# A hybrid trunk layer with 16 routed experts: the last expert's outputs dealt by one-hot products, the last norm folded, the first down product split

**Profile.** One profiled execution on the slowest core, in us unless ns is written; L12 is line 12 of the kernel. 1 busy time (PEld: TensorE's weight loads), 2 busy tenths in 40 slices (PEclk: granted clock), 3 DMA queues, 4 the chain that ended last, 5 costly groups with the idle time before them and its releaser, 6 DMA issues.

```text
span 946.4 us, 14702 instructions
## 1 busy us (share of the span) xinstructions
PE 880.4 (93%) x5287; PEld 764.5 (81%) x5287; DVE 591.9 (63%) x757; ACT 447.0 (47%) x652; POOL 111.3 (12%) x169
## 2 busy tenths in 40 slices
PE   5999999989899999999999997999999999982898
PEld 4878888878799999999878885888888888871686
DVE  5476445875344443333535676989989989974752
ACT  5412443333233232222421355888888888873431
POOL 3435620000000000000001050000000000004300
PEclk9999999999999999999999997999999999996799
DMA  8024794120454745632300399999999999995311
GB/s 314 1 90 123 203 299 125 46 79 12 126 168 150 222 157 161 200 95 90 110 23 1 149 349 350 411 411 412 411 411 413 411 411 413 411 349 190 100 45 56
DMA packets 97074, 201.09 MB, mean 212 GB/s; under 512 B 6670, under 2 KB 44206, under 8 KB 97024
## 3 DMA queue, kind: packets, MB, share of 16 engines
q1 hardware_dynamic: 88384, 170.32, 49.4%
q0 software_dynamic: 8640, 30.09, 9.4%
HBM read 173.08 MB, written 27.30 MB: 212 GB/s over the span
## 4 chain that ended last, share of the span: by engine, by line
PE 85%; DVE 5%; DMA 3%; issue 2%; POOL 2%; ACT 2%; SPq 0%; POOLq 0%; ACTq 0%; DVEq 0%
PE bank L451 25%; PE bank L453 24%; PE bank L452 24%; PE bank L1712 2%; PE bank L1879 2%; PE bank L2058 2%; PE bank L1826 1%; POOL moe_rows L756 1%; PE bank L1921 1%; DMA x<-in_x_prompt 1%; PE bank L1895 1%; DMA moe_rows<-h,slotm 1%; DVE wlo L407 1%; PE bank L2082 1%; PE bank L1839 1%
## 5 line engine op out<-in xcount | busy, mean ns | idle before, releaser
L407 DVE TENSOR_TENSOR wlo<-raw,whi 128x1024 fp32r<-128x1024 f32 (+1 forms) x266 | 309.1, 1189 | 124.8 <-ACT whi L403 120.4
L403 ACT ACTIVATE whi<-raw 128x1024 fp32r<-128x1024 f32 (+1 forms) x266 | 269.7, 1033 | 149.9 <-PE bank L453 137.0
L451 PE MATMUL bank<-hh,whi 128*128 128x320 f32 x448 | 142.3, 318 | 0.0
L452 PE MATMUL bank<-hh,wlo 128*128 128x320 f32 x448 | 138.7, 310 | 0.0
L453 PE MATMUL bank<-hl,whi 128*128 128x320 f32 x448 | 138.7, 309 | 0.0
L451 PE MATMUL bank<-whi,hh 128*128 128x512 f32 x280 | 114.8, 410 | 7.6 <-DVE hl L1162 5.3
L452 PE MATMUL bank<-whi,hl 128*128 128x512 f32 x280 | 111.7, 399 | 0.0
L453 PE MATMUL bank<-wlo,hh 128*128 128x512 f32 x280 | 111.6, 399 | 0.0
L451 PE MATMUL bank<-whi,xh 128*128 128x512 f32 x256 | 102.4, 400 | 1.5 <-issue 1.5
L453 PE MATMUL bank<-wlo,xh 128*128 128x512 f32 x256 | 100.8, 394 | 0.0
L452 PE MATMUL bank<-whi,xl 128*128 128x512 f32 x256 | 100.6, 393 | 0.0
(11 more groups left out here) (251 smaller groups left out, 1305.7 us busy)
## 6 DMA issues: line engine op xcount, KB each, us to landing
raw<-in_w_exp_gate SPq DMA_DIRECT2D x64, 512.0 KB, 9.3
raw<-in_w_exp_up SPq DMA_DIRECT2D x64, 512.0 KB, 10.6
raw<-in_w_exp_down SPq DMA_DIRECT2D x64, 512.0 KB, 10.2
raw<-in_w_in SPq DMA_DIRECT2D x40, 512.0 KB, 6.3
moe_rows<-zero POOLq DMA_DIRECT2D x16, 512.0 KB, 13.1
kc<-in_cache_k SPq DMA_DIRECT2D x16, 512.0 KB, 5.0
vc<-in_cache_v SPq DMA_DIRECT2D x8, 1024.0 KB, 5.2
moe_out<-y POOLq DMA_DIRECT2D x16, 512.0 KB, 7.0
```

What stands on the lines that cost most here:

```text
L403: nc.scalar.activation(part(whi[:, u.slot], short), part(raws[u.raw], short), ACT.Copy).then_inc(s_hi, 1)
L407: nc.vector.tensor_tensor(out=part(wlo[:, u.slot], short), in0=part(raws[u.raw], short), in1=part(whi[:, u.slot], short).bitcast(F32), op= ...
L451: pe.matmul(out, a_hi, b_hi, start=first, stop=False, skip_group_check=True)
L452: pe.matmul(out, a_lo, b_hi, start=False, stop=False, skip_group_check=True)
```

**Starting point.**

- median of 3 runs: 945.7 us (945.68 to 946.35)
- profiled execution: 948.08 us, span 946.4 us, granted clock 0.97
- PE (TensorE matmul) busy: 880.4 us (93%), 5287 instructions
- DVE (VectorE) busy: 591.9 us (63%)
- ACT (ScalarE) busy: 447.0 us (47%)
- chain that ended last: PE 85%, DVE 5%, DMA 3%, issue 2%, POOL 2%, ACT 2%

**Reference program.**

```python
def hier_moe(h, w_rg, b_rg, w_re, b_re, w_eg, w_eu, w_ed):
    ...                                # top 1 of 4 groups, then top 2 of its 4 experts
    out = jnp.zeros_like(h)
    for e in range(N_EXPERTS):         # 16
        y = (jax.nn.silu(h @ w_eg[e]) * (h @ w_eu[e])) @ w_ed[e]   # 1024 -> 512 -> 1024
        out = out + gate[..., e:e + 1] * y
    return out

def merge_and_channel(x, ...):
    ...
    x = x + hier_moe(rmsnorm(x, lw['ln_ffn']), ...)
    gate = jax.nn.sigmoid(rmsnorm(x, lw['ln_ple']) @ lw['w_ple_gate'])   # 1024 x 1024
    return x + gate * (p @ lw['w_ple_proj'])
```

**Patch.** Two changes in one. First: the last expert's outputs are no longer stored and gathered. Its 128 places are made as one-hot columns (`oh15`), transposed once (`places_t`), and its outputs, split in two, are multiplied by them in each tile (`last_dealt`); VectorE adds the product with that expert's gate (`last_added`). The gathers read zeros where a token went to the last expert, start after expert 14's store, and have five buffers for four. The last norm is folded: `ln_ple` scales the rows of `w_ple_gate` while they are split (`gate_hi`, `gate_lo`), and the reciprocal root scales the input of the sigmoid, so `x` itself is transposed. The last expert's hidden rows get buffers of their own (`mhz`, `mlz`) and are transposed in the middle of expert 14's down product. Second: expert 0's down product is split, one unit before expert 1's rows are transposed, one right after, two after expert 1's gate and up products; loads follow that order.

```diff
--- before.py
+++ after.py
         mr = sb("mr", [P, 2, NT, NE])
         slotf = sb("slotf", [P, 6, 2, NT])
         gate = sb("gate", [P, 2, NT])
+        gate15s, gate15 = slotf[:, 4], slotf[:, 5, 0]
+        lnp = sb("lnp", [P, KD])
         slot = sb("slot", [P, 2, NT], I32)
         slotm = sb("slotm", [P, 2, NT], I32)
         slotv = sb("slotv", [P, 2, NT], I32)
...
+        NYG = 5
         yg = at("yg", [P, NYG, D], F32, VV.start)
-        hn3, eo, junk3 = QK.lay(("hn3", [P, 2, D], F32), ("eo", [P, 4, W], F32), ("junk3", [P, D], F32))
+        yh, yl, eo, junk3 = QK.lay(("yh", [P, 2, W], F32R), ("yl", [P, 2, W], F32R), ("eo", [P, 4, W], F32),
+                                   ("junk3", [P, D], F32))
+        oh15 = at("oh15", [P, NT, C], F32, HT.start + 8 * D * 4 + NT * C * 4)
+        mhz, mlz = [at(n, [P, FE // P, P], F32R, HT.start + 8 * D * 4 + i * FE * 4) for i, n in enumerate(("mhz", "mlz"))]
+        places_t = at("places_t", [P, T], F32R, lnb_off)
 
         bank = [ctx.enter_context(nc.psum_tensor(f"bank{i}", [P, 512], F32)) for i in range(8)]
...
             dve.wait_ge(s_hi, u.count())
             nc.vector.tensor_tensor(out=part(wlo[:, u.slot], short), in0=part(raws[u.raw], short),
                                     in1=part(whi[:, u.slot], short).bitcast(F32), op=ALU.subtract).then_inc(s_lo, 1)
+
+        def gate_hi(act, i):
+            u = Unit(U_G + i)
+            act.wait_ge(s_raw[u.raw], u.loaded())
+            act.wait_ge(s_mm, u.mm(RING))
+            if i == 0:
+                act.wait_ge(s_lnp, 16)
+            for kk in range(2):
+                k = 2 * (i % 4) + kk
+                ins = nc.scalar.activation(whi[:, u.slot, kk], raws[u.raw][:, kk], ACT.Copy, scale=lnp[:, k:k + 1])
+            ins.then_inc(s_hi, 1)
+
+        def gate_lo(dve, i):
+            u = Unit(U_G + i)
+            dve.wait_ge(s_hi, u.count())
+            for kk in range(2):
+                k = 2 * (i % 4) + kk
+                ins = nc.vector.scalar_tensor_tensor(out=wlo[:, u.slot, kk], in0=raws[u.raw][:, kk], scalar=lnp[:, k:k + 1],
+                                                     in1=whi[:, u.slot, kk].bitcast(F32), op0=ALU.mult, op1=ALU.subtract)
...
                 sp.dma_start(raws[u.raw].rearrange("p a c -> p (a c)"), src).then_inc(s_raw[u.raw], 16)
 
             sp.wait_ge(s_hn, 2 * NT)
-            sp.dma_start(lnb[:, :], I["ln_ple"].to_broadcast([P, D])).then_inc(s_ln, 16)
             for j in range(4):
                 load_rows(Unit(U_M + j), gate_up_src(0, j))
             sp.wait_ge(s_rt, 1)
             for j in range(4, 8):
                 load_rows(Unit(U_M + j), gate_up_src(0, j))
             sp.wait_ge(s_sq, 2 * NT)
-            for j in range(4):
-                if j == 2:
-                    sp.wait_ge(s_mm, 5 * (U_P + 2))
-                load_rows(Unit(U_M + 8 + j), gate_up_src(1, j))
+            for j in range(2):
+                load_rows(Unit(U_M + 8 + j), down_src(0, j))
+            sp.wait_ge(s_mm, 5 * (U_P + 2))
+            for j in range(2):
+                load_rows(Unit(U_M + 10 + j), gate_up_src(1, j))
             sp.wait_ge(s_scat, 16 * 2 * NT)
             sp.dma_start(xe[:, 1], Xd[C:2 * C, :]).then_inc(s_xe[1], 16)
+            sp.wait_ge(s_xt, 2)
+            sp.dma_start(xe[:, 0], Xd[2 * C:3 * C, :]).then_inc(s_xe[0], 16)
+            for j in range(2, 8):
+                load_rows(Unit(U_M + 10 + j), gate_up_src(1, j))
+            for j in range(2, 4):
+                load_rows(Unit(U_M + 16 + j), down_src(0, j))
+            for j in range(4):
+                load_rows(Unit(U_M + 20 + j), gate_up_src(2, j))
 
             def expert_loads(e, par, rows_next=True):
...
-            with sp.Fori(0, NE // 2 - 1) as i:
-                expert_loads(2 * i + 1, 1)
+            with sp.Fori(0, NE // 2 - 2) as i:
                 expert_loads(2 * i + 2, 0)
+                expert_loads(2 * i + 3, 1)
+            expert_loads(NE - 2, 0)
             expert_loads(NE - 1, 1, rows_next=False)
             for j in range(4):
                 load_rows(Unit(U_G - 4 + j), down_src(NE - 1, j))
+            for i in range(4):
+                load_unit(sp, Unit(U_G + i), rows(flat("w_ple_gate"), 2 * i, 0))
 
             sp.wait_ge(s_flag, 1)
...
                 pool.wait_ge(s_y, 2 * e + 2)
                 pool.dma_start(Yd[bass.ds(e * C, C), :], y[:, par]).then_inc(s_yo[par], 16)
 
-            with pool.Fori(0, NE // 2) as i:
+            with pool.Fori(0, NE // 2 - 1) as i:
                 store_y(2 * i, 0)
                 store_y(2 * i + 1, 1)
+            store_y(NE - 2, 0)
             with pool.If(over > 0):
...
@@ -785,23 +844,21 @@
                     pool.wait_ge(s_o_st, 16 * o + 16)
                     pl_.tensor_tensor(free_[0:1], ones1[0:1], ones1[0:1], ALU.add).then_inc(s_o_free, 1)
             pool.wait_ge(s_yo[0], 16 * NE // 2)
-            pool.wait_ge(s_yo[1], 16 * NE // 2)
+            pool.wait_ge(s_yo[1], 16 * (NE // 2 - 1))
+            pool.wait_ge(s_yz, 16)
+            pool.wait_ge(s_lo, Unit(U_G - 5).count())
 
             def gather(i, n_rows):
-                if i >= 2 * NT:
-                    return
                 if i >= NYG:
-                    pool.wait_ge(s_yu, i - NYG + 1)
+                    pool.wait_ge(s_yu, added(i - NYG))
                 pool.indirect_dma_start(out=yg[:, i % NYG, :], out_offset=None, in_=Yd[0:n_rows, :],
                                         in_offset=bass.IndirectOffsetOnAxis(ap=slot[:, i % 2, i // 2:i // 2 + 1], axis=0)
                                         ).then_inc(s_yg[i % NYG], 16)
 
             def gather_all(n_rows):
-                for i in range(NYG):
+                for i in range(2 * NT):
                     gather(i, n_rows)
                 for t in range(NT):
-                    gather(NYG + 2 * t, n_rows)
-                    gather(NYG + 2 * t + 1, n_rows)
                     row_rms(2 * NT + t)
...
             for j in range(4, 8):
                 hi(U_M + j)
             silu(0, Unit(U_M + 3))
-            for j in range(8, 12):
+            for j in range(8, 11):
                 hi(U_M + j)
+            act.wait_ge(s_gt, 1)
+            sc.activation(places_t[:, 0:4 * P], bank[2][:, :], ACT.Copy).then_inc(s_g, 1)
+            sc.activation(places_t[:, 4 * P:], bank[3][:, 0:P], ACT.Copy).then_inc(s_g, 1)
+            hidden_hi(0)
+            hi(U_M + 11)
+            hi(U_M + 12)
             rows_hi(1)
-
-            def expert_scalar(e, par, turn, rows_next=True):
+            hi(U_M + 13)
+
+            def last_hi(n):
+                act.wait_ge(s_mm, Unit(U_G - 1).half(n))
+                sc.activation(yh[:, n], bank[n][:, :], ACT.Copy).then_inc(s_yh, 1)
+
+            def expert_scalar(e, par, turn):
                 u = lambda j: Unit(U_M - 4 + j, NSTREAM, e)
                 for j in range(4, 8):
...
+            rows_hi(2)
+            hi(U_M + 22)
+            hi(U_M + 23)
+            out_rows(0, 0, 0, 0, Unit(U_M + 19))
+            out_rows(1, 0, 0, 0, Unit(U_M + 19))
             expert_scalar(2, 0, 0)
             with act.Fori(1, NE // 2 - 1) as i:
                 expert_scalar(2 * i + 1, 1, i)
                 expert_scalar(2 * i + 2, 0, i)
-            expert_scalar(NE - 1, 1, NE // 2 - 1, rows_next=False)
-            hidden_hi(NE - 1)
-            out_rows(0, NE - 1, 1, NE // 2 - 1, Unit(U_G - 1))
-            out_rows(1, NE - 1, 1, NE // 2 - 1, Unit(U_G - 1))
+            u = lambda j: Unit(U_M - 4 + j, NSTREAM, NE - 1)
+            for j in range(4, 8):
+                split_hi(act, u(j))
+            hidden_hi(NE - 2)
+            silu(NE - 1, u(3))
+            for j in range(8, 14):
+                split_hi(act, u(j))
+            hidden_hi(NE - 1, mhz)
+            split_hi(act, u(14))
+            out_rows(0, NE - 2, 0, NE // 2 - 1, u(11))
+            out_rows(1, NE - 2, 0, NE // 2 - 1, u(11))
+            split_hi(act, u(15))
+            for i in range(3):
+                gate_hi(act, i)
+            last_hi(0)
+            last_hi(1)
+            gate_hi(act, 3)
 
             act.wait_ge(s_flag, 1)
...
-                sc.activation(eo[:, i % 4], bank[t][:, :], ACT.Sigmoid).then_inc(s_free, 1)
-
-            square(2 * NT, junk3, s_yu, 2)
+                sc.activation(eo[:, i % 4], bank[t][:, :], ACT.Sigmoid, scale=rr[:, 2 * NT + t:2 * NT + t + 1]
+                              ).then_inc(s_free, 1)
+
             for t in range(NT):
-                if t + 1 < NT:
-                    square(2 * NT + t + 1, junk3, s_yu, 2 * t + 4)
                 if t >= 2:
                     gates(0, t - 2)
                 for half in range(2):
                     norm_hi(G_F + 2 * t + half, t, half)
+                square(2 * NT + t, junk3, s_yu, 4 * t + 4)
             gates(0, NT - 2)
             for i in range(4, 7):
-                hi(U_G + i)
+                gate_hi(act, i)
             gates(0, NT - 1)
```

(192 more changed lines are left out.)

15 lines of the change are left out of this document (8 added, 7 removed).

**Estimate beforehand.** TensorE was taken never to wait from about 577 us to the last expert; only idle time around that could shrink. 3.5 + 1.5 + 8.5 - 2.6 + 2.5 = 13.4 gave 932.3 us; range: gathers up to 4 us late, front gaining 0 to 5.

**Outcome.** New time over old: 0.9909, so faster.

The kernel after took 937.0 us in the median of 4 runs (935.7 to 938.95), the kernel before 945.69; the ratio is 0.9909 (95% interval 0.9893 to 0.9925), so it is faster by 0.9%. The profiled execution took 938.95 us, its span is 937.3 us (946.4 before).

The account below looks back on a forecast made before the run.

Parts of the forecast that it names:

- the tail: Last down product to the end: gains of 3.5 us wait, 1.5 us clock, 8.5 us gap, less 2.6 us dealing products.
- the front: Around expert 1's rows: splitting expert 0's down product covers their split, less time at low clock; 2.5 us gained of possible 5.
- the gap: Between last down product and last projection: store and gathers move ahead; 15 to 17 us instead of about 25, 8.5 gained.
- the last down product: Last expert's down product: hidden rows ready early remove its 3.5 us wait, and the clock holds, another 1.5 us.
- the dealing products: Last expert's outputs dealt on TensorE: 12 matmuls for three later tiles cost 2.6 us.
- The strongest way to the other side: Weight stream at 411 GB/s turns gains into waits, the tail's VectorE work outlasts TensorE's: 948 us; chance of slower 0.03.

**Why the prediction was right in direction and near the edge in size.**

The prediction was 932.3 us, 927.0 to 937.5; the kernel took 937.0 us. The direction and most of the tail held; the front did not. Of the 13.4 us forecast, the traces of before and after show 9.1 (the medians 8.7): 2.5 are missing in the front, 1.6 in the gap between the last down product and the last projection, 0.2 in the dealing products. The spread that the prediction names, gathers late by up to 4 us and a front of 0 to 5, would give 929.8 to 938.8 and not 927.0 to 937.5; 937.0 lies in both.

**The main cause.** The kernel is faster by two things in its tail. First, the norm before the last projection no longer stands between the last add of a tile and its transposes. Folded alone into the old kernel, it took 940.6 us instead of 945.8 (ratio 0.9947), and the gap between the last down product and the last projection went from 24.9 to 18.8 us. Second, the last expert's hidden rows are ready early, so its down product follows the one before at once. From the transposes of expert 1's hidden rows to the end of that product it takes 247.9 us in all four kernels with this part, and 252.9 in the kernel before. With these two alone, and nothing dealt, the kernel took 934.7 us (0.9884), no slower than the whole change at 937.0 (0.9909).

**The last down product: right.** It was put at 3.5 us of wait and 1.5 us of clock; 5.0 us were measured. The granted clock of 840 to 850 us is 1.00 (2.4 GHz). In the kernel before, the first matmuls after its wait for the low part of the hidden rows followed each other by 0.43 us and not by 0.23, at half that clock (1.2 GHz). The prediction's 0.21 us for a matmul is a mean with short transposes in it; the matmuls of the weights take 0.23 us at full clock.

**The gap: right in kind, 1.6 us too large, and put down to the wrong part.** It was to shrink by 8.5 us, since the store and the gathers move ahead of the last down product. It shrank by 6.9, from 24.9 to 17.9 us. The gathers were to land some 7 us after the last down product; the second landed 10.0 us after it (850.97 to 860.95), and the 8 us for what follows were right (7.9 to the first projection matmul). The missing 3 us are the store of expert 14's outputs. Issued while the last weights were still loading, it took 6.3 us and not the 2.9 us that the prediction read from an emptier stretch. The page of the kernel before had the price of a store beside weight loads, 7.0 us in the median of 16 (512 KB each, us to landing):

```profile
moe_out<-y POOLq DMA_DIRECT2D x16, 512.0 KB, 7.0
```

With the last four units loaded later, the store took 3.7 us, the gap was 15.7 us and the kernel 934.3 us (0.987). The Trainium skill says in "DMA: Bandwidth & Descriptors", section "Issuing engines are not separate DMA queues", that DMAs started by different engines run on the same 16 DMA engines and interleave; by that rule a store of GpSimd is slowed by loads of SyncE, and this pair of runs agrees (6.3 us beside the loads, 3.7 without the last four of them). The prediction named the early gathers as the source of the gain, and did not price the fold by itself. Yet the fold alone brings the gap to 18.8 us, where the six kernels with the old tail have 23.0 to 24.9. Against a tail with fold and early hidden rows but nothing dealt (gap 19.5 us), the early gathers and the dealing take just 1.5 to 1.6 us more off it, which is less than that spread.

**The dealing products: right in size; the dealing as a whole brought nothing that shows.** 12 matmuls on later tiles were put at 2.6 us. From the first projection matmul to the end it took 67.5 to 68.4 us in the three kernels with dealing, and 65.6 in the kernel before, so 1.9 to 2.8 us more. Against the tail with nothing dealt (65.0 us) that is 2.5 to 3.4 us, for the 1.5 to 1.6 us off the gap: a loss of 1.0 to 1.8 us in the traces. The times show no gain (936.2 us with the dealing, 934.7 without, neither with the split first product), but their intervals overlap, and a loss stays unproven.

**The front: the step that failed.** The split down product was to gain 2.5 us, by covering the split of expert 1's rows and leaving less time at low clock. Alone, it took 945.6 us (0.9997, 0.9987 to 1.0007); taken out of the whole change, it left 936.2 us against 937.0. The trace of the kernel with the split alone says why. The first part waits for expert 0's hidden values and their two parts, and starts at 573.89, when expert 1's rows are landing (573.7 in the kernel before); their transposes then start at 576.62 and not at 573.76. The moved work thus only takes the place of what was waited for. And TensorE still waits 2.8 + 1.4 us, where it waited 4.6 + 1.5, so the clock falls just the same, and the moved matmuls run at 0.43 us each instead of 0.23. With idle matmuls in the waits the granted clock stayed at 1.00 (2.4 GHz) where it had been 0.50 (1.2 GHz). From the router's sums to the transposes of expert 1's hidden rows it then took 59.4 us without the split and 59.6 us with it; unfilled it took 61.4 to 63.2 us in four kernels without the split and 61.8 to 62.2 us in three with it. So the low clock is what costs the front 2.0 to 3.9 us, not the order of the work, and the split removes neither the wait nor the clock. The Trainium skill tells of the same in "TensorE: Matmul & The Clock Gate", section "HAM oscillation — how this bites in real kernels": waits for DMA between matmuls put the clock back, and the next work starts slow. These traces agree: behind the 4.6 us wait for expert 1's rows the granted clock was 0.50.

**The strongest way to the other side did not come.** TensorE was never held by the weight stream in the expert stage: 600 to 820 us is busy without a wait in both kernels.

**What stays open.** With the waits filled the whole kernel gained 1.8 us (0.9981), less than the 3.9 us by which its front was shorter than that of the kernel before. The fronts of single traces differ by 1.8 us with the same work in them, which covers most of that; why the clock stayed low for 12 matmuls behind 4.6 + 1.5 us of waiting in one kernel, and for 6 behind 4.2 + 1.5 us in another, is not known. The part of the program ahead of the router, which no run changes in its computation, ends between 538.7 and 541.3 us in these traces; single traces are not to be read finer than that across its length. The early hidden rows and the dealing were not run by themselves on the old kernel; their worth is read from differences between kernels.

**What to carry to other kernels.**

Before moving work into a wait, check in the trace when its inputs are ready: work that becomes ready as the wait ends only takes the place of what was waited for, and if idle time is left the clock may fall all the same, as it did here with 2.8 + 1.4 us left. A norm between a gather and a product costs its whole chain (square, root, scale) for the first tile; scaling the weights as they are split and the result as it leaves took it off the path, and from the first projection matmul to the end the kernel took no longer (65.3 us, 65.6 before). When a store moves ahead into a stretch full of loads, price it there (the page of the profile lists the stores that already run beside loads), and hold back the loads that nobody needs yet.

**What the runs showed of the hardware that was not expected.**

- A float32 matmul of 128 columns is two instructions in the trace and takes 0.227 us at full clock (40 of them: 80 instructions, 9.09 us), as long as a float32r matmul of 512 columns.
- A 512 KB store from SBUF took 2.89 us where the DMA engines had little else to do and 6.31 us beside the last weight loads; it took 3.7 us with the last four of those loads held back.
- Splitting a unit with a scale per partition in two halves took 4.14 us for three units on VectorE, 1.38 us a unit, against 1.19 us for the unscaled one.
- With the same work on TensorE up to there, the granted clock stayed at half for 12 matmuls of 512 columns behind waits of 4.6 + 1.5 us in one kernel, for 13 behind 4.3 + 1.5 us in another and for 6 behind 4.2 + 1.5 us in a third.
